# Four tiles between routing and the spreading of the gates: another split of the first expert layer

## The chip, the core and the metric

The program runs on one core of a Trainium2 chip. It is timed in device microseconds (us) for one whole execution; smaller is better. A core has five engines that run their own instruction lists at the same time and meet only through semaphores: TensorE (PE in the rows), VectorE (DVE), ScalarE (ACT), GpSimd (POOL) and SyncE (SP), which here only starts transfers. PEld is TensorE's loading of weights, which runs beside its matmuls.

## The reference, cut to what matters

One decoder layer ends in a PEER feed-forward stage: for each of 512 tokens, 8 heads pick 16 of 128 x 128 = 16384 experts, and the picked experts' rows are weighed and added up.

```
v1, i1 = lax.top_k(s1, PEER_TOPK)
v2, i2 = lax.top_k(s2, PEER_TOPK)
...
eidx = jnp.take_along_axis(cidx, pos, axis=-1)
gates = jax.nn.softmax(top_s, axis=-1)
u = expert_u[eidx]
vv = expert_v[eidx]
act = jax.nn.gelu(jnp.einsum('nhkd,nd->nhk', u, xb).astype(F32), approximate=False)
return jnp.einsum('nhk,nhkd->nd', (gates * act).astype(vv.dtype), vv)
```

## The kernel before

The kernel doesn't gather for three of the four blocks of 128 tokens. It multiplies all 16384 rows of `expert_u` by the 384 tokens of those blocks (the first expert layer, 128 tiles of 128 experts, in `route_stage`), lays the gates out as a dense table, and multiplies with all rows of `expert_v` in `value_stage`. Only for the last block, its "own" tokens, does GpSimd gather 128 rows per token, and VectorE takes a dot product for each (`take_dot`, L1377); 104 of the 128 dot products are made in `route_stage`.

**One tile of the first layer.** SyncE loads 128 rows of `expert_u` into one of four buffers (`raw`). ScalarE rounds them to the high part `u_hi` (L1300), one of two buffers; it may do so for tile e when TensorE is done with tile e-2. A second engine forms the low part `u_lo = raw - u_hi`, in one of two buffers. TensorE then runs 24 matmuls (L1585 to L1587: high by high, high by low, low by high, for 8 slices of the depth), ScalarE applies GELU (L1254), and SyncE stores the result. The buffer of `raw` is loaded again, four tiles ahead, once the low part is formed.

**The stage has three phases, and a list of numbers, not a scheduler, says which tile is in which.** The function `run` of `route_stage` walks TensorE and ScalarE through them; VectorE has its own walk.

- Phase 0, tiles 0 to 63, four times 16. GpSimd forms the low parts (`low` at L1340). VectorE routes meanwhile, one block of tokens per 16 tiles: `best_keys`, `best_pairs` (L1417 to L1424) and `list_experts` (L1438 to L1468). It weaves own dot products into that; each call of `list_experts` after the first holds four of them (`own_dot(0)` to `own_dot(3)`).
- Phase 1, tiles 64 to 111, three times 16, the second and third time by a loop. VectorE forms the low part (`low` at L1370), and for eight tokens per tile builds one-hot rows and gated rows (`hots`, L1499 and L1504); TensorE places them with 24 small matmuls (L1607), ScalarE moves them to a table and writes that to memory. VectorE adds one own dot product per tile. Between them, once, stand `finish` (the softmax of the last block of tokens, before the low part of the third tile of the phase) and `split_gates` (before the seventh).
- Phase 2, tiles 112 to 127. VectorE forms the low part and 8 own dot products are spread over the tiles.

**GpSimd's list in phase 0** is 17 low parts, then in turn one gather (L1830) and one low part, with gather number e-16 behind the low part of tile e. Gather k writes into a ring of four and so waits until own dot product k-4 has been made by VectorE. After the last low part only gathers follow, then the first four gathers of `value_stage`.

**VectorE's list** holds the `low` of tile 64 behind the whole `list_experts` of the fourth block of tokens.

At the end of the stage all engines meet; `value_stage` then starts from loads that SyncE has begun.

Of the kernel before, what the change touches and what calls it, by code (L numbers as in the profile page):

```python
# [26 lines left out]
NB = T // P  # L27
# [16 lines left out]
DENSE = NB - 1  # L44
# [1069 lines left out]
def route_stage(t, qy, y, hi, lo, raw, early, u_d, gates_d, active_d, v_d, eidx, w_own, ahead):  # L1114
# [2 lines left out]

    nc = t.nc  # L1120
    N = PK
    BODY, BODIES = 16, (4, DENSE, 1)
    START = (0, 64, 112)
    TOK = 8
    RING = 4
    DOTS = (16, 16, 8)
# [10 lines left out]
    with ExitStack() as ctx:  # L1137
# [35 lines left out]
        def run(eng, step):  # L1173

            for i in range(BODIES[0]):
                for j in range(BODY):
                    step(0, i, j, i == 0)
            for j in range(BODY):
                step(1, 0, j, True)
            with eng.Fori(1, BODIES[1]) as i:  # L1180
                for j in range(BODY):
                    step(1, i, j, False)
            for j in range(BODY):
                step(2, 0, j, True)

        def number(phase, i, j):
            return START[phase] + BODY * i + j

        def turn(phase, i, j):

            return START[phase] // 4 + BODY // 4 * i + j // 4

# [3 lines left out]

        def low_wait(eng, phase, i, j):

            if phase == 0:
                eng.wait_ge(u_low, number(phase, i, j) + 1)  # L1200
            else:
                eng.wait_ge(u_low_late, number(phase, i, j) + 1 - START[1])

        with nc.Block() as block:

            @block.sync
            def _(sp):
# [3 lines left out]
                def store(e, par):  # L1211
                    sp.wait_ge(active, e + 1)
                    sp.dma_start(active_d[e], act_s[:, par, :]).then_inc(kept_a[par], 16)

                def four(i, late, base):
                    for par in range(4):
                        e = 4 * i + par
                        sp.wait_ge(u_low_late if late else u_low, e - 3 - base)
                        load(e, par)
                        store(e - 6, (par - 6) % 4)  # L1220

                for e in range(4, 8):
                    sp.wait_ge(u_low, e - 3)
                    load(e, e % 4)
                    if e >= 6:
                        store(e - 6, e - 6)
                with sp.Fori(2, START[1] // 4 + 1) as i:
                    four(i, False, 0)
                with sp.Fori(START[1] // 4 + 1, N // 4) as i:
                    four(i, True, START[1])  # L1230
                for par in range(2):
# [127 lines left out]
            def _(dve):  # L1359
# [8 lines left out]
                def low(e, j):  # L1368
                    dve.wait_ge(u_high, e + 1)
                    d.tensor_tensor(u_lo[:, j % 2, :], raw[:, j % 4, :], u_hi[:, j % 2, :].bitcast(F32),  # L1370
                                    ALU.subtract).then_inc(u_low_late, 1)

                def take_dot(k, r, landed):
                    dve.wait_ge(rows_in[r], landed)
                    if not (isinstance(k, int) and k == 0):
                        dve.wait_ge(dot, k)
                    d.scalar_tensor_tensor(waste[:], ring[:, r, :], 1.0, h_tok[:], ALU.mult, ALU.mult,  # L1377
                                           accum_out=dots[:, bass.ds(k, 1)]).then_inc(dot, 1)
# [95 lines left out]
                def finish(i):  # L1474
                    dve.wait_ge(s["exps"], i + 1)
                    link(d.tensor_reduce(total[:], soft[:], AX.X, ALU.add))
                    link(d.reciprocal(total[:], total[:]))
                    gates_out = out[:, 3, :] if i else gate_own[:]
                    d.tensor_tensor(gates_out.rearrange("p (h k) -> p h k", h=PH), soft[:],
                                    total[:].unsqueeze(2).to_broadcast([P, PH, PTOP]), ALU.mult).then_inc(s["chosen"], 1)  # L1480

                def split_gates(i):

                    dve.wait_ge(s["slots"], i)
                    cols = tokens(i)
                    for k in (1, 2):
                        link(d.tensor_tensor(rest[:], gate[:, cols] if k == 1 else rest[:], piece[:, k - 1, cols, 0],
                                             ALU.subtract))
                        link(d.tensor_copy(piece[:, k, cols, :], rest[:].unsqueeze(2).to_broadcast([P, P, 2])))

                def hots(i, j, head):

                    at = BODY * i + j
                    if not (head and j < 2):
                        dve.wait_ge(s["placed"], 2 * (at - 1))
                    pairs_of = lambda ap, n: ap.unsqueeze(2).to_broadcast([P, n, P // 2, 2])
                    row = iota[:].rearrange("p (k two) -> p k two", two=2).unsqueeze(1).to_broadcast(
                        [P, 2 * TOK, P // 2, 2])
                    d.tensor_tensor(hot[:, j % 2].rearrange("p n s (k two) -> p (n s) k two", two=2), row,  # L1499
                                    pairs_of(slot[:, bass.ds(at * TOK, TOK)].rearrange("p n s two -> p (n s) two"),  # L1500
                                             2 * TOK), ALU.is_equal).then_inc(s["hots"], 1)
                    dve.wait_ge(s["hots"], at + 1)
                    for k in range(3):
                        last = d.tensor_tensor(  # L1504
                            gated[:, j % 2, k].rearrange("p n (k two) -> p n k two", two=2),
                            hot[:, j % 2, :, 1, :].rearrange("p n (k two) -> p n k two", two=2),
                            pairs_of(piece[:, k, bass.ds(at * TOK, TOK), :], TOK), ALU.mult)
                    last.then_inc(s["hot"], 1)
# [12 lines left out]
                def step(phase, i, j, head):  # L1521
                    if phase == 0:
                        return
                    if phase == 1 and head and j == 2:
                        finish(NB - 1)
                    if phase == 1 and head and j == 6:
                        split_gates(NB - 1)
                    low(number(phase, i, j), j)
                    if phase == 1:
                        hots(i, j, head)  # L1530
                    per = DOTS[phase]
                    for q in range(per * j // BODY, per * (j + 1) // BODY):
                        column = FIRST_DOT[phase] + per * i + q
                        landed = 16 * (FIRST_DOT[phase] // RING + per // RING * i + q // RING + 1)
                        take_dot(column, q % RING, landed)

                for j in range(BODY):
                    step(1, 0, j, True)
                with dve.Fori(1, BODIES[1]) as i:
                    for j in range(BODY):  # L1540
                        step(1, i, j, False)
                for j in range(BODY):
                    step(2, 0, j, True)
                dve.wait_ge(s["gelu"], 1)
                d.tensor_tensor(w_own[:, 0:EARLY_DOTS], gelu_own[:, 0:EARLY_DOTS], gate_own[:, 0:EARLY_DOTS], ALU.mult)
# [305 lines left out]
def build(nc, a):  # L1851

    with ExitStack() as outer:
# [29 lines left out]
        with ExitStack() as peer:  # L1883
            eidx = peer.enter_context(nc.sbuf_tensor("own_experts", [P, PH * PTOP], U32))
            w_own = peer.enter_context(nc.sbuf_tensor("own_weights", [P, PH * PTOP], F32))
            hi = peer.enter_context(nc.sbuf_tensor("h2_hi", [P, DC, T], F32R))
            lo = peer.enter_context(nc.sbuf_tensor("h2_lo", [P, DC, T], F32R))
            qy = peer.enter_context(nc.sbuf_tensor("qy", [P, 2 * PH, T], F32))
            raw = peer.enter_context(nc.sbuf_tensor("raw", [P, 4, D], F32))
            early = peer.enter_context(nc.sbuf_tensor("early", [P, 2 * PK * CH], F32))  # L1890
            y = peer.enter_context(nc.sbuf_tensor("h2", [P, DC, T], F32))
            ahead = peer_buffers(t, lambda name, shape, dt: peer.enter_context(nc.sbuf_tensor(name, shape, dt)), qy, early, y,
                                 a["u_rows"], a["v"].rearrange("a b d -> (a b) d"), eidx)

            def first_tiles(sp):
                sp.dma_start(early[:, 0:2 * PH * P], a["keys"].rearrange("p a b -> p (a b)")).then_inc(ahead["keys"], 16)
                for e in range(4):
                    sp.dma_start(raw[:, e, :], a["u"][e]).then_inc(ahead["u"][e], 16)

            project_stage(t, "query", a["w_query"], 2 * PH, x, V_LN2, hi, lo, lambda i: qy[:, i, :], y=y, then=first_tiles)  # L1900
            route_stage(t, qy, y, hi, lo, raw, early, a["u"], a["gates"], a["active"], a["v"], eidx, w_own, ahead)
            value_stage(t, raw, a["v"], a["gates"], a["active"], w_own, ahead)
# [66 lines left out]
```

## Time and profile before

| what | us |
|---|---|
| median of three runs | 1842.98 (1841.90 to 1850.01) |
| the profiled execution | 1841.45 |
| its span in the trace | 1839.7 |
| TensorE busy in the span | 1689.5 (92%) |
| VectorE busy | 1406.2 (76%) |
| first expert layer, tiles 64 to 111 and 112 to 127 | from 921.8 to 1267.3 |

The profiled execution is 1.5 us shorter than the median, and its span is 1.75 us shorter than its own time; the rest lies before the first and behind the last recorded instruction. A row of the timeline gives the start, the duration, engine, line, operation and tiles; in brackets, where there was one, the idle time of the engine before it and what ended it. The matmuls of TensorE overlap: the next one starts about half a duration after the one before, and the ends are modelled. The windows' PEclk is the clock that TensorE was granted, 1.00 being 2.4 GHz and 0.50 being 1.2 GHz.

### The profile page before, as it was taken

The numbers are of one execution on the slowest core, as the hardware profiler recorded it, in microseconds if no ns is written. First come the engines' busy times: TensorE is split into PE (matmuls) and PEld (weight loads), VectorE is DVE, ScalarE is ACT, GpSimd is POOL, SyncE is SP. The second block draws the span as 40 slices with busy tenths as digits, with TensorE's granted clock in tenths as the row PEclk, the third lists the DMA queues.
The fourth block names the chain that finished last, engine by engine and source line by source line (L and its number), as shares of the span: only waits on it lengthen the run. The fifth ranks groups of instructions, "written<-read, shape, count | busy, mean of one in ns | idle before, by whom it ended". The sixth has DMA issues, their size and how long they took to land. (4 is left out here: it accounts for less than half of the span.)

```text
span 1839.7 us, 28598 instructions
## 1 busy us (share of the span) xinstructions
PE 1689.5 (92%) x9877; PEld 1540.6 (84%) x9877; DVE 1406.2 (76%) x2543; ACT 694.4 (38%) x1050; POOL 483.6 (26%) x340
## 2 busy tenths in 40 slices
PE   6997798876989999999799998996999999999997
PEld 3875587544758899999699998996999999999996
DVE  4776877867232388999999998933888888888885
ACT  4663223245143233433344443432333333333333
POOL 1000000001010367877523332311333333322220
PEclk9999899887999999999999999998999999999999
DMA  3321000001123358888778887887999999999992
GB/s 109 101 81 57 1 21 15 23 1 46 48 90 116 120 166 271 285 281 258 237 267 316 319 320 277 319 270 253 367 380 377 372 381 372 371 367 335 349 354 105
DMA packets 149138, 404.56 MB, mean 220 GB/s; under 512 B 14100, under 2 KB 71700, under 8 KB 145592
## 3 DMA queue, kind: packets, MB, share of 16 engines
q1 hardware_dynamic: 108728, 243.99, 39.4%
q0 software_dynamic: 36864, 134.23, 19.3%
q10 hardware_dynamic: 3456, 25.17, 3.5%
q8 instruction: 53, 0.87, 0.2%
q14 instruction: 37, 0.30, 0.0%
HBM read 350.90 MB, written 52.44 MB: 219 GB/s over the span
## 5 line engine op out<-in xcount | busy, mean ns | idle before, releaser
L1585 PE MATMUL bank<-h_hi,rt_u_hi 128*128 128x384 f32 x1024 | 352.9, 345 | 26.6 <-DVE rt_u_lo L1370 15.3
L1750 PE MATMUL bank<-va_w_hi,va_v_hi 128*128 128x384 f32 x1024 | 343.0, 335 | 17.2 <-DVE va_w_lo L1701 17.2
L1587 PE MATMUL bank<-h_hi,rt_u_lo 128*128 128x384 f32 x1024 | 344.8, 337 | 0.4 <-issue 0.4
L1586 PE MATMUL bank<-h_lo,rt_u_hi 128*128 128x384 f32 x1024 | 344.6, 337 | 0.0
L1752 PE MATMUL bank<-va_w_hi,va_v_lo 128*128 128x384 f32 x1024 | 342.6, 335 | 0.0
L1751 PE MATMUL bank<-va_w_lo,va_v_hi 128*128 128x384 f32 x1024 | 342.6, 335 | 0.0
L1300 ACT ACTIVATE rt_u_hi<-raw 128x1024 fp32r<-128x1024 f32 x128 | 135.7, 1061 | 386.0 <-PE bank L1587 385.7
L1678 ACT ACTIVATE va_v_hi<-raw 128x1024 fp32r<-128x1024 f32 x128 | 135.8, 1061 | 335.8 <-PE bank L1752 320.9
L1830 POOL DMA_INDIRECT h<-u_rows_dram,own_experts x128 | 172.4, 1347 | 287.4 <-DVE own_waste L1377 275.2
L1836 POOL DMA_INDIRECT qy<-v_dram,own_experts x128 | 131.2, 1025 | 372.6 <-DVE va_own L1728 368.0
L1585 PEld LDWEIGHTS bank<-h_hi,rt_u_hi 128*128 128x128 f32 x1024 | 194.5, 190 | 30.4 <-DVE rt_u_lo L1370 15.6
L1701 DVE TENSOR_TENSOR va_v_lo<-raw,va_v_hi 128x1024 fp32r<-128x1024 f32 x128 | 156.7, 1224 | 74.4 <-ACT va_v_hi L1678 74.2
L1750 PEld LDWEIGHTS bank<-va_w_hi,va_v_hi 128*128 128x128 f32 x1024 | 192.8, 188 | 18.1 <-DVE va_v_lo L1701 17.8
L1340 POOL TENSOR_TENSOR rt_u_lo<-raw,rt_u_hi 128x1024 fp32r<-128x1024 f32 x64 | 157.9, 2468 | 149.0 <-ACT rt_u_hi L1300 148.8
L1586 PEld LDWEIGHTS bank<-h_lo,rt_u_hi 128*128 128x128 f32 x1024 | 194.5, 190 | 0.0
L1587 PEld LDWEIGHTS bank<-h_hi,rt_u_lo 128*128 128x128 f32 x1024 | 193.9, 189 | 0.0
L1751 PEld LDWEIGHTS bank<-va_w_lo,va_v_hi 128*128 128x128 f32 x1024 | 192.8, 188 | 0.0
L1752 PEld LDWEIGHTS bank<-va_w_hi,va_v_lo 128*128 128x128 f32 x1024 | 192.7, 188 | 0.0
L1728 DVE SCALAR_TENSOR_TENSOR va_own<-qy,own_weights,va_own 128x1024 f32<-128x1024 f32 x128 | 163.8, 1280 | 0.0
L1377 DVE SCALAR_TENSOR_TENSOR own_waste<-h,bank 128x1024 bf16<-128x1024 f32 x104 | 126.6, 1218 | 6.4 <-issue 3.1
L1370 DVE TENSOR_TENSOR rt_u_lo<-raw,rt_u_hi 128x1024 fp32r<-128x1024 f32 x64 | 78.4, 1225 | 48.0 <-ACT rt_u_hi L1300 46.5
L1504 DVE TENSOR_TENSOR qy<-qy,rt_piece 128x1024 bf16<-128x1024 bf16 x144 | 91.0, 687 | 5.1
(328 smaller groups left out, 2718.2 us busy)
## 6 DMA issues: line engine op xcount, KB each, us to landing
raw<-u_dram SPq DMA_DIRECT2D x128, 512.0 KB, 4.3
raw<-v_dram SPq DMA_DIRECT2D x128, 512.0 KB, 6.8
active_scratch<-rt_act SPq DMA_DIRECT2D x128, 192.0 KB, 5.4
gates_scratch<-early ACTq DMA_DIRECT2D x24, 1024.0 KB, 7.1
early<-gates_scratch SPq DMA_DIRECT2D x16, 1536.0 KB, 11.3
early<-active_scratch SPq DMA_DIRECT2D x128, 192.0 KB, 7.9
in_raw<-w_in_dram SPq DMA_DIRECT2D x22, 512.0 KB, 3.5
query_raw<-w_query_dram SPq DMA_DIRECT2D x16, 512.0 KB, 3.5
```

The lines of the kernel that those rows point to most:

```text
L1300: a(u_hi[:, j % 2, :], raw[:, j % 4, :], ACT.Copy).then_inc(u_high, 1)
L1340: nc.gpsimd.tensor_tensor(u_lo[:, e % 2, :], raw[:, e % 4, :], u_hi[:, e % 2, :].bitcast(F32), ALU.subtract).then_inc(u_low, 1)
L1585: mm(bank, u_hi[:, j % 2, cols], hi[:, c, 0:TD], start=c == 0, stop=False)
L1586: mm(bank, u_hi[:, j % 2, cols], lo[:, c, 0:TD], start=False, stop=False)
L1587: last = mm(bank, u_lo[:, j % 2, cols], hi[:, c, 0:TD], start=False, stop=c == DC - 1)
L1678: nc.scalar.activation(v_hi[:, par, :], raw[:, j, :], ACT.Copy).then_inc(v_high, 1)
L1701: nc.vector.tensor_tensor(out, a, high.bitcast(F32), ALU.subtract).then_inc(done, 1)
L1728: nc.vector.scalar_tensor_tensor(own[:], ring[:, j, :], w_own[:, bass.ds(e, 1)], own[:], ALU.mult, ALU.add).then_inc(added, 1)
L1750: mm(bank, v_hi[:, j, cols], w_hi[:, j, :], start=start, stop=False)
L1751: mm(bank, v_hi[:, j, cols], w_lo[:, j, :], start=False, stop=False)
L1752: last = mm(bank, v_lo[:, j, cols], w_hi[:, j, :], start=False, stop=stop)
L1830: t.nc.gpsimd.indirect_dma_start(out=u_ring[:, k % RING, :], out_offset=None, in_=u_rows, in_offset=bass.IndirectOffsetOnAxis(ap=eidx[:, k ...
```

## The change

A fourth phase of four tiles, the bridge, is put between phases 0 and 1 (its number in the code is 3). Phase 0 is tiles 0 to 63 as before, the bridge 64 to 67, phase 1 is tiles 68 to 115 and phase 2 tiles 116 to 127, twelve instead of sixteen. In the bridge GpSimd forms the low parts, TensorE and ScalarE do the plain tile, and VectorE does nothing for it. The 8 own dot products of phase 2 are spread over twelve tiles.

```diff
     BODY, BODIES = 16, (4, DENSE, 1)
-    START = (0, 64, 112)
+    BRIDGE = 4
+    START = (0, NB * BODY + BRIDGE, (NB + DENSE) * BODY + BRIDGE, NB * BODY)
+    LAST = N - START[2]
...
             for i in range(BODIES[0]):
                 for j in range(BODY):
                     step(0, i, j, i == 0)
+            for j in range(BRIDGE):
+                step(3, 0, j, True)
...
-            for j in range(BODY):
+            for j in range(LAST):
                 step(2, 0, j, True)
...
-            if phase == 0:
+            if phase in (0, 3):
                 eng.wait_ge(u_low, number(phase, i, j) + 1)
...
-                    per = DOTS[phase]
-                    for q in range(per * j // BODY, per * (j + 1) // BODY):
+                    per, tiles = DOTS[phase], LAST if phase == 2 else BODY
+                    for q in range(per * j // tiles, per * (j + 1) // tiles):
```

GpSimd's loop of low part and gather runs to `START[1]`, which is now 68. Its list from the low part of tile 62 to the end of the stage, before (`h<-u_rows_dram` is a gather for the own tokens, `qy<-v_dram` one for `value_stage`):

```order
L1340 TENSOR_TENSOR rt_u_lo<-raw,rt_u_hi 128x1024
L1830 DMA h<-u_rows_dram,own_experts 128x1024
L1340 TENSOR_TENSOR rt_u_lo<-raw,rt_u_hi 128x1024
L1830 DMA h<-u_rows_dram,own_experts 128x1024 x61
L1836 DMA qy<-v_dram,own_experts 128x1024 x4
L1204 UNCONDITIONAL_BRANCH
```

The same stretch of GpSimd's list, now (the lines are five further down):

```order
L1345 TENSOR_TENSOR rt_u_lo<-raw,rt_u_hi 128x1024
L1835 DMA h<-u_rows_dram,own_experts 128x1024
L1345 TENSOR_TENSOR rt_u_lo<-raw,rt_u_hi 128x1024
L1835 DMA h<-u_rows_dram,own_experts 128x1024
L1345 TENSOR_TENSOR rt_u_lo<-raw,rt_u_hi 128x1024
L1835 DMA h<-u_rows_dram,own_experts 128x1024
L1345 TENSOR_TENSOR rt_u_lo<-raw,rt_u_hi 128x1024
L1835 DMA h<-u_rows_dram,own_experts 128x1024
L1345 TENSOR_TENSOR rt_u_lo<-raw,rt_u_hi 128x1024
L1835 DMA h<-u_rows_dram,own_experts 128x1024
L1345 TENSOR_TENSOR rt_u_lo<-raw,rt_u_hi 128x1024
L1835 DMA h<-u_rows_dram,own_experts 128x1024 x57
```

Four low parts have been put among the gathers, so that gathers 47 to 50 each stand ahead of one of them.

ScalarE's list from the high part of tile 64 on, before (`rt_u_hi` is the high part, `rt_act` the GELU, `rt_soft` the exponential of the last block of tokens, `early<-bank` the move of placed gates):

```order
L1300 ACTIVATE rt_u_hi<-raw 128x1024
L1254 ACTIVATE rt_act<-bank 128x384
L1300 ACTIVATE rt_u_hi<-raw 128x1024
L1254 ACTIVATE rt_act<-bank 128x384
L1280 ACT_TABLE_LOAD
L1280 ACTIVATE rt_soft<-rt_soft 128x128
L1300 ACTIVATE rt_u_hi<-raw 128x1024
L1254 ACT_TABLE_LOAD
L1254 ACTIVATE rt_act<-bank 128x384
L1274 ACTIVATE early<-bank 128x128x4 x2
```

The same list from the high part of tile 67 on, now:

```order
L1305 ACTIVATE rt_u_hi<-raw 128x1024
L1259 ACTIVATE rt_act<-bank 128x384
L1305 ACTIVATE rt_u_hi<-raw 128x1024
L1259 ACTIVATE rt_act<-bank 128x384
L1305 ACTIVATE rt_u_hi<-raw 128x1024
L1259 ACTIVATE rt_act<-bank 128x384
L1285 ACT_TABLE_LOAD
L1285 ACTIVATE rt_soft<-rt_soft 128x128
L1305 ACTIVATE rt_u_hi<-raw 128x1024
L1259 ACT_TABLE_LOAD
L1259 ACTIVATE rt_act<-bank 128x384
L1279 ACTIVATE early<-bank 128x128x4 x2
```

The exponential of the last block of tokens now stands behind the high part of tile 69 instead of that of tile 65.

## Rows read from the trace of the kernel before

**Rows 1.** The page: span, and the group of GpSimd's low parts.

```profile
span 1839.7 us, 28598 instructions
...
L1340 POOL TENSOR_TENSOR rt_u_lo<-raw,rt_u_hi 128x1024 fp32r<-128x1024 f32 x64 | 157.9, 2468 | 149.0 <-ACT rt_u_hi L1300 148.8
```

**Rows 2.** The waits of TensorE from 900 to 1290: total, times, longest.

```profile
PE bank L1585 <- DVE rt_u_lo L1370: 15.3, 1, 15.3
PE bank L1585 <- issue: 5.1, 1, 5.1
```

**Rows 3.** Timeline of TensorE around tile 64: start, duration, instruction, idle before.

```profile
906.18 0.34 PE L1587 MATMUL bank<-h_hi,rt_u_lo 128*128 128x384 f32 x1
...
921.82 0.69 PE L1585 MATMUL bank<-h_hi,rt_u_hi 128*128 128x384 f32 x1 [15.31 <-DVE rt_u_lo L1370]
...
927.56 1.51 PE L1607 MATMUL bank<-qy 128*128 128x128 bf16 x24
```

**Rows 4.** Windows: length, busy time of the five engines, PEclk, DMA share, GB/s.

```profile
910.00:912.00 2.00, 0.00 (x0) 0.00 (x0) 1.93 (x3) 0.00 (x0) 1.03 (x1) 0.85 0.18 27
...
922.00:924.00 2.00, 2.00 (x7) 2.00 (x8) 1.97 (x3) 0.00 (x0) 0.58 (x1) 0.50 0.52 72
924.00:926.00 2.00, 2.00 (x11) 2.00 (x9) 2.00 (x5) 0.00 (x0) 0.00 (x0) 0.74 0.90 352
```

**Rows 5.** Timeline of GpSimd behind its last low part, that of tile 63.

```profile
901.97 1.03 POOL L1830 DMA_INDIRECT h<-u_rows_dram,own_experts  x1
909.34 1.68 POOL L1830 DMA_INDIRECT h<-u_rows_dram,own_experts  x1 [6.34 <-DVE own_waste L1377]
```

**Rows 6.** Timeline of ScalarE: the high parts of tiles 64 and 65.

```profile
902.45 1.06 ACT L1300 ACTIVATE rt_u_hi<-raw 128x1024 fp32r<-128x1024 f32 x1 [2.72 <-PE bank L1587]
...
906.61 1.06 ACT L1300 ACTIVATE rt_u_hi<-raw 128x1024 fp32r<-128x1024 f32 x1 [2.73 <-PE bank L1587]
```

**Rows 7.** Timeline of VectorE: list_experts of the fourth block, first low part.

```profile
903.72 0.23 DVE L1441 CAST rt_second<-rt_num_f 128x128 bf16<-128x128 f32 x1
...
907.85 1.22 DVE L1377 SCALAR_TENSOR_TENSOR own_waste<-h,bank 128x1024 bf16<-128x1024 f32 x1
...
919.40 1.22 DVE L1377 SCALAR_TENSOR_TENSOR own_waste<-h,bank 128x1024 bf16<-128x1024 f32 x1
...
920.54 1.22 DVE L1370 TENSOR_TENSOR rt_u_lo<-raw,rt_u_hi 128x1024 fp32r<-128x1024 f32 x1
```

**Rows 8.** Timeline of GpSimd during list_experts of the third block.

```profile
825.41 2.42 POOL L1340 TENSOR_TENSOR rt_u_lo<-raw,rt_u_hi 128x1024 fp32r<-128x1024 f32 x1 [0.59 <-ACT rt_u_hi L1300]
...
835.56 1.69 POOL L1830 DMA_INDIRECT h<-u_rows_dram,own_experts  x1 [2.62 <-DVE own_waste L1377]
837.27 2.37 POOL L1340 TENSOR_TENSOR rt_u_lo<-raw,rt_u_hi 128x1024 fp32r<-128x1024 f32 x1
839.81 1.05 POOL L1830 DMA_INDIRECT h<-u_rows_dram,own_experts  x1 [0.16 <-issue]
840.87 2.69 POOL L1340 TENSOR_TENSOR rt_u_lo<-raw,rt_u_hi 128x1024 fp32r<-128x1024 f32 x1
843.71 1.76 POOL L1830 DMA_INDIRECT h<-u_rows_dram,own_experts  x1
```

**Rows 9.** Timeline of VectorE in the same stretch, list_experts of the third block.

```profile
825.54 2.37 DVE L1441 CAST rt_second<-rt_num_f 128x128 bf16<-128x128 f32 x1
...
834.06 1.22 DVE L1377 SCALAR_TENSOR_TENSOR own_waste<-h,bank 128x1024 bf16<-128x1024 f32 x1
...
848.95 1.22 DVE L1377 SCALAR_TENSOR_TENSOR own_waste<-h,bank 128x1024 bf16<-128x1024 f32 x1
```

**Rows 10.** Timeline of VectorE: the low parts of tiles 123 and 127, in phase 2.

```profile
1243.49 1.23 DVE L1370 TENSOR_TENSOR rt_u_lo<-raw,rt_u_hi 128x1024 fp32r<-128x1024 f32 x1 [2.93 <-ACT rt_u_hi L1300]
...
1260.13 1.23 DVE L1370 TENSOR_TENSOR rt_u_lo<-raw,rt_u_hi 128x1024 fp32r<-128x1024 f32 x1 [2.94 <-ACT rt_u_hi L1300]
```

**Rows 11.** Windows: a stretch in the middle of phase 1.

```profile
980.00:1070.00 90.00, 90.00 (x785) 87.48 (x783) 87.66 (x115) 39.34 (x66) 28.54 (x16) 1.00 0.87 324
```

**Rows 12.** Timelines of ScalarE's and SyncE's queues: last gate write, first gate read.

```profile
1205.06 0.35 ACTq L1263 DMA_DIRECT2D gates_scratch<-early  x1
...
1246.08 0.58 SPq L1233 DMA_DIRECT2D early<-gates_scratch  x1
```

More of the change, by code:

```diff
@@ L1541, in _ @@
                         step(1, i, j, False)
-                for j in range(BODY):
+                for j in range(LAST):
                     step(2, 0, j, True)
```

## The prediction

> **What bounds the kernel now.** I read the waits of TensorE first, since it is busy for most of the span. In the two later phases of the first layer two of them count: 15.3 us, once, for VectorE's low part of tile 64, and 5.1 us, once, with no releaser [rows 2]. The timeline places the first: tile 63's last matmul starts at 906.18 and ends at 906.52, tile 64 starts at 921.82 [rows 3]. Its low part starts at 920.54, right behind the last own dot product of the fourth list_experts, at 919.40 [rows 7]. The data had long been there: ScalarE's high part of tile 64 starts at 902.45 and that of tile 65 at 906.61 [rows 6]. GpSimd, which had formed 64 low parts [rows 1], ends its gather 47 at 903.00 and then waits 6.34 us to gather again [rows 5]. So TensorE stands still for an engine that is busy with something else.
>
> The pause costs more than its length. The granted clock falls during it (0.85 in the window from 910, 0.50 in that from 922) and rises within the window from 924 [rows 4]. Tile 64's 24 matmuls take 927.56 - 921.82 = 5.74 us [rows 3], where a tile at full clock takes (1260.13 - 1243.49) / 4 = 4.16 us [rows 10]. The low clock thus took 1.58 us, and the whole loss is 15.31 + 1.58 = 16.9 us.
>
> **The change part by part.** The plain tiles only move: four more before phase 1 and four fewer behind it, 4 x 4.16 = 16.64 us [rows 10] added and removed. Phase 1 keeps its 48 tiles. What counts is how much of the 16.9 us is left.
>
> *Tile 64.* GpSimd is free at 903.00 [rows 5], and the high part is ready at 902.45 + 1.06 = 903.51 [rows 6]. The low part would run from 903.6 to 906.0, before tile 63 ends. TensorE goes on without a wait, until 906.52 + 4.16 = 910.68.
>
> *Tile 65.* Here the change adds a wait. Low part 65 is queued on GpSimd behind gather 48, which waits for own_dot(0). Before the change that gather held up only other gathers; now TensorE waits for what stands behind it. I take its time from the third list_experts, a rehearsal: there low parts of phase 0 met the same list. VectorE's cast at L1441 took 2.37 us instead of 0.23, when a low part had started at 825.41, 0.13 before it [rows 7, 8, 9]. In the bridge, low part 64 starts at 903.6, 0.12 before the cast at 903.72; I take the whole delay of 2.14 us. The first own dot product then starts at 907.85 + 2.14 = 909.99. In the rehearsal it started at 834.06, its gather at 835.56, and the low part behind ended at 837.27 + 2.37 = 839.64, 5.58 later [rows 8, 9]. So low part 65 ends at 915.6, and TensorE waits 915.6 - 910.7 = 4.9 us. Without the cast's delay it would be 2.8; the rehearsal is nearer, so I take 4.9.
>
> *Clock.* Does it fall in 4.9 us? Before, it fell inside the window from 910, so some 3.5 to 5.5 us after TensorE had stopped [rows 3, 4]. I take that it falls and costs the 1.58 us of tile 64 again; the bounds are nothing and 2.5, since it depends on where the pause lies.
>
> *Tile 66.* In the rehearsal the next low part ended at 840.87 + 2.69, 9.5 us behind the start of the first dot [rows 8, 9]; here that is 919.5. TensorE ends tile 65 at 915.6 + 4.16 + 1.58 = 921.3. No wait.
>
> *Tile 67.* Its high part waits for the end of tile 65, its low part for that: 921.3 + 0.1 + 1.06 + 0.1 + 2.4 = 925.0, against tile 66's end at 925.5. Gather 50, at 843.71 to 845.47 in the rehearsal [rows 8], is over by 921.4. No wait, by 0.5 us.
>
> *Tile 68.* The list from L1441 to its last dot took 848.95 + 1.22 - 825.54 = 24.6 us in the rehearsal and 919.40 + 1.22 - 903.72 = 16.9 in the fourth block [rows 7, 9]. In the bridge it ends between 922.8 and 928.4. Low part 68 also waits for high part 68, some 1.3 us behind the end of tile 66, so to 926.8. At worst it is ready at 928.4 + 1.2 = 929.6, and TensorE ends tile 67 at 929.7. No wait.
>
> What is left is 4.9 + 1.6 = 6.5 of the 16.9 us: **10.4 us** fewer.
>
> *Costed at nothing.* Gathers 48 to 51 start up to 3 us later; their dots are made in phase 1, over 10 us later. ScalarE's exponential moves behind tile 69's high part, and VectorE's `finish`, which needs it, stands before the low part of tile 70, two VectorE tiles later. The loads of tiles 64 to 67 were issued before the pause. In phase 1 TensorE is busy for 90.00 of 90 us and VectorE for 87.66 [rows 11]; TensorE sets the pace and passes the gain on, and VectorE starts the phase with more lead than before. In phase 2 VectorE waits 2.9 us in a tile [rows 10], enough for a dot product of 1.2. The last gate write comes 41 us before SyncE reads the first gates [rows 12]; with four tiles fewer, 24 us are left. The transition to `value_stage` hangs on the last tiles alone and moves as a whole.
>
> *The port.* VectorE's short cast took as long as the low part that had started just before it [rows 8, 9]. The Trainium skill, "SBUF — State Buffer", section "Who interferes with whom", says that VectorE and GpSimd share a pair of ports, and that whichever of two conflicting instructions comes second is blocked wholly until the first is through; it speaks against handing GpSimd more low parts here, and the row agrees. By it all four low parts could block VectorE, the first rival below.
>
> **The rivals.**
> 1. VectorE is held up by every low part, four times 2.4 = 9.6 us. The list ends at 920.62 + 9.6 = 930.2, low part 68 at 931.4, 1.7 us behind TensorE. 8.7 us fewer. For it: the rehearsal stretched the list by 7.7. Against: low part 67 comes late, when little of the list is left.
> 2. The pause is shorter or the clock holds through it: 12 us fewer, up to 14 with a pause of 2.8 us.
> 3. The 5.1 us without a releaser [rows 2] show a second time, as the program's code is cut elsewhere. With the low clock 5.1 + 1.6 = 6.7; 3.7 us fewer. Against: no loop gained or lost a tile.
> 4. The change does nothing: low parts 65 to 67 each wait for the list so long that TensorE reaches tile 68 as late as before, 10 us later than forecast. No time differs by over 1 us then. Against: rows 8.
> 5. Slower: the clock stays low through the bridge. A pause brought it down before; if the waits of tiles 65 to 68 followed each other so that it never rose, each tile would take up to twice 4.16, 16.6 us for four, 15 more than counted: 4.6 us slower. It decides from where the low clock lasts some 24 us instead of the 3 of tile 64 (each us of it costs half). Against: it rose about 3 us after TensorE had gone on [rows 3, 4], and I find no second wait.
>
> **How the numbers follow.** The sum stands against the profiled execution, 1841.45: 1831.0. The median before is 1.5 us above it; 1842.98 - 10.4 = 1832.6. I say 1832. On the median's scale rival 1 gives 1834.3, rival 2 1829 to 1831, rival 3 1839.3, rival 4 1843, rival 5 1847.6. Chances: forecast 0.60, rival 1 0.13, rival 2 0.13, rival 3 0.07, rival 4 0.04, rival 5 0.03. The range 1829 to 1838 holds the forecast and rivals 1 and 2, some 0.85. About 0.5% is what a measurement of this kernel can tell from no change, 9.2 us; the forecast lies little beyond that. I count four fifths of its 0.60 and all of rival 2 as faster: 0.61. The rest of the forecast, rivals 1, 3 and 4 and most of 5 are within 0.5%: 0.36. Slower by more: 0.03.
>
> **What would show it.** In the profile of after, TensorE's wait for VectorE's low part is gone; in its place stands one for GpSimd's, of about 5 us, before tile 65, with PEclk at 0.50 for some 3 us behind it; the cast at L1446 takes some 2.3 us; tile 68 starts without a wait, about 8 us later than tile 64 did. Two or more waits in the bridge, a wait for VectorE at tile 68, or a second wait without a releaser would prove steps wrong.

## The result

| | before | after |
|---|---|---|
| median, six runs each (us) | 1842.94 | 1830.03 |
| lowest to highest | 1839.11 to 1850.01 | 1826.24 to 1831.25 |
| ratio, 95% interval | | 0.9919 (0.9897 to 0.9942) |
| profiled execution, and its span | 1841.45, 1839.7 | 1830.74, 1829.0 |

The kernel is faster, by 0.8%. By the ratio that is 14.9 us of 1842.94 (10.7 to 19.0), by the medians 12.9; the forecast was 10.4. On the scale of the ratio the time is 1828.0, below the range that began at 1829; the median itself, 1830.03, lies just inside it. The pause before tile 64 changed nearly as the prediction wrote; a wait that the prediction left as it was, the 5.1 us without a releaser, went away as well.

The page of after: span, the two groups that answer to [rows 1] and to the wait for GpSimd, and the queue that loads TensorE's code. The lines are five further down than before.

```profile
span 1829.0 us, 28595 instructions
...
q8 instruction: 44, 0.72, 0.2%
...
L1590 PE MATMUL bank<-h_hi,rt_u_hi 128*128 128x384 f32 x1024 | 352.6, 344 | 11.2 <-POOL rt_u_lo L1345 11.0
...
L1345 POOL TENSOR_TENSOR rt_u_lo<-raw,rt_u_hi 128x1024 fp32r<-128x1024 f32 x68 | 167.8, 2468 | 152.3 <-ACT rt_u_hi L1305 152.0
```

GpSimd forms 68 low parts instead of 64; the 11.0 us of waiting for them are those of the whole first layer. The waits of TensorE in after from 900 to 1290 (total, times, longest), all that there are:

```profile
PE bank L1755 <- DVE va_w_lo L1706: 16.5, 1, 16.5
PE bank L1590 <- POOL rt_u_lo L1345: 4.9, 1, 4.9
PE bank L1612 <- ACT rt_gate L1294: 1.2, 1, 1.2
```

Both rows of [rows 2] are gone. Before had three rows beside those two:

```profile
PE bank L1750 <- DVE va_w_lo L1701: 16.4, 1, 16.4
PE bank L1607 <- ACT rt_gate L1289: 1.2, 1, 1.2
PE bank L1587 <- issue: 0.4, 1, 0.4
```

So the 16.5 and the 1.2 of after aren't new. The 15.3 us for VectorE have become 4.9 for GpSimd, as forecast. The 5.1 without a releaser, which the prediction let stand, are missing too. This is the timeline of TensorE behind the wait of 4.9:

```profile
920.92 0.69 PE L1590 MATMUL bank<-h_hi,rt_u_hi 128*128 128x384 f32 x1 [4.92 <-POOL rt_u_lo L1345]
```

GpSimd in the bridge (low part 64, gather 48, low part 65, gather 49, low part 66), the rows that answer to [rows 5]:

```profile
908.92 2.39 POOL L1345 TENSOR_TENSOR rt_u_lo<-raw,rt_u_hi 128x1024 fp32r<-128x1024 f32 x1 [0.59 <-ACT rt_u_hi L1305]
916.80 1.69 POOL L1835 DMA_INDIRECT h<-u_rows_dram,own_experts  x1 [5.49 <-DVE own_waste L1382]
918.51 2.35 POOL L1345 TENSOR_TENSOR rt_u_lo<-raw,rt_u_hi 128x1024 fp32r<-128x1024 f32 x1
921.03 1.04 POOL L1835 DMA_INDIRECT h<-u_rows_dram,own_experts  x1 [0.16 <-issue]
922.08 2.66 POOL L1345 TENSOR_TENSOR rt_u_lo<-raw,rt_u_hi 128x1024 fp32r<-128x1024 f32 x1
```

VectorE in the same stretch (the cast, the first and the last own dot product of the list, low part 68), against [rows 7]:

```profile
909.05 2.35 DVE L1446 CAST rt_second<-rt_num_f 128x128 bf16<-128x128 f32 x1
...
915.30 1.22 DVE L1382 SCALAR_TENSOR_TENSOR own_waste<-h,bank 128x1024 bf16<-128x1024 f32 x1
...
927.77 1.22 DVE L1382 SCALAR_TENSOR_TENSOR own_waste<-h,bank 128x1024 bf16<-128x1024 f32 x1
...
933.48 1.23 DVE L1375 TENSOR_TENSOR rt_u_lo<-raw,rt_u_hi 128x1024 fp32r<-128x1024 f32 x1 [4.48 <-ACT rt_u_hi L1305]
```

The cast lasts 2.35 us where low part 64 started 0.13 us before it, as in the rehearsal. Low part 65 ends at 920.86, 5.56 us behind the start of the first own dot product (5.58 in the rehearsal), and TensorE starts 0.06 later. VectorE's list is through at 928.99 and then waits 4.48 us for the high part of tile 68; it isn't late.

**One measure for all runs.** Executions differ by up to 5.7 us in when the first layer starts: the first high part starts at 612.56 in before and at 617.98 in after, at between 612.3 and 618.0 in all eight profiles, whichever the kernel. I leave that out by measuring from the start of ScalarE's high part of tile 65 to that of tile 127, both of which follow TensorE's tiles; this stretch is called the measure below. The rows are of before (that of tile 65 stands in [rows 6], here that of tile 127) and of after (tiles 65, 66, 67 and 127):

```profile
1259.04 1.06 ACT L1300 ACTIVATE rt_u_hi<-raw 128x1024 fp32r<-128x1024 f32 x1 [2.72 <-PE bank L1587]
```

```profile
911.94 1.06 ACT L1305 ACTIVATE rt_u_hi<-raw 128x1024 fp32r<-128x1024 f32 x1 [2.72 <-PE bank L1592]
916.10 1.06 ACT L1305 ACTIVATE rt_u_hi<-raw 128x1024 fp32r<-128x1024 f32 x1 [2.73 <-PE bank L1592]
928.22 1.06 ACT L1305 ACTIVATE rt_u_hi<-raw 128x1024 fp32r<-128x1024 f32 x1 [10.68 <-PE bank L1592]
...
1247.66 1.06 ACT L1305 ACTIVATE rt_u_hi<-raw 128x1024 fp32r<-128x1024 f32 x1 [2.72 <-PE bank L1592]
```

Before: 1259.04 - 906.61 = 352.4 us. After: 1247.66 - 911.94 = 335.7. So 16.7 us fewer between the same two tiles, with the same matmuls between them. That the profiled execution of after, 1830.74, meets the forecast of 1831.0 is luck: its first layer started 5.4 us later than that of before, which hides a third of the 16.7. The 16.7 come from two places:

- *The pause.* The high part of tile 66 started 21.2 us behind that of tile 65 before, where 4.16 would do: 17.05 lost, the 16.9 of the prediction with the handing over. In after the two stand 4.16 apart, and the high part of tile 67 follows 928.22 - 916.10 = 12.12 later: 7.96 lost, 4.92 of waiting and 3.04 of low clock. 9.1 us fewer.
- *The loop of phase 1.* Before, the high parts of tiles 97 and 98 stand 13.19 us apart, where the others of the loop stand some 5.58 apart. In after none of the loop stands further apart. 7.6 us fewer.

9.1 + 7.6 = 16.7. The second place in before: the timeline of TensorE, and the windows around it (length, busy time of the five engines, PEclk, DMA share, GB/s).

```profile
1108.81 0.68 PE L1585 MATMUL bank<-h_hi,rt_u_hi 128*128 128x384 f32 x1 [5.06 <-issue]
```

```profile
1104.00:1108.00 4.00, 0.00 (x0) 0.00 (x0) 3.86 (x6) 0.83 (x2) 1.55 (x1) 0.74 0.61 147
1108.00:1112.00 4.00, 3.19 (x10) 3.20 (x11) 1.05 (x2) 0.00 (x0) 0.94 (x1) 0.50 0.98 407
1112.00:1116.00 4.00, 3.63 (x27) 3.33 (x26) 0.00 (x0) 0.38 (x1) 0.00 (x0) 0.90 0.54 206
```

TensorE waits 5.06 us for nothing that the profile shows, at tile 96, the first tile of the loop's second and last pass; the low clock behind it and a second stop of 0.37 us at 1114.72, also without a releaser, take the other 2.5. The queue that loads TensorE's code carried 53 packets and 0.87 MB in before, 16.4 KB each, and 44 packets and 0.72 MB in after. (That q8 is this queue is taken from the runs below: where instructions were added to TensorE alone, its packets changed and the 37 of the other queue with instruction packets, q14, didn't.) The packets of the loop's second pass show where the nine are missing. In before, from 1104 to 1200:

```profile
q8 instruction: 9, 0.15, 0.7%
```

In after, from 1116 to 1205, all queues that moved anything:

```profile
q1 hardware_dynamic: 4606, 11.54, 38.9%
q0 software_dynamic: 2269, 8.25, 23.0%
q10 hardware_dynamic: 1152, 8.39, 22.9%
```

In the first pass the queue brought six packets in either kernel. In the second it brought nine in before, two of them within 1 us of TensorE's stop at 1103.74, and none in after. What vanished is code that was loaded a second time.

### The profile page after: what moved, and what is told of

Its sections match the earlier page's. It is cut to its first block and busy times, and to the rows that moved or that the text cites. A ratio compares the mean times of both kernels' runs of the same rounds, so it can differ in the third digit from the quotient of the medians.

```text
span 1829.0 us, 28595 instructions
## 1 busy us (share of the span) xinstructions
PE 1693.3 (93%) x9877; PEld 1543.5 (84%) x9877; DVE 1404.0 (77%) x2539; ACT 695.1 (38%) x1050; POOL 493.9 (27%) x344
## 3 DMA queue, kind: packets, MB, share of 16 engines
q0 software_dynamic: 36864, 134.23, 19.4%
## 5 line engine op out<-in xcount | busy, mean ns | idle before, releaser
L1755 PE MATMUL bank<-va_w_hi,va_v_hi 128*128 128x384 f32 x1024 | 343.7, 336 | 16.5 <-DVE va_w_lo L1706 16.5
L1756 PE MATMUL bank<-va_w_lo,va_v_hi 128*128 128x384 f32 x1024 | 343.3, 335 | 0.0
L1757 PE MATMUL bank<-va_w_hi,va_v_lo 128*128 128x384 f32 x1024 | 343.3, 335 | 0.0
L1345 POOL TENSOR_TENSOR rt_u_lo<-raw,rt_u_hi 128x1024 fp32r<-128x1024 f32 x68 | 167.8, 2468 | 152.3 <-ACT rt_u_hi L1305 152.0
L1755 PEld LDWEIGHTS bank<-va_w_hi,va_v_hi 128*128 128x128 f32 x1024 | 193.2, 189 | 17.4 <-DVE va_v_lo L1706 16.7
L1375 DVE TENSOR_TENSOR rt_u_lo<-raw,rt_u_hi 128x1024 fp32r<-128x1024 f32 x60 | 73.4, 1224 | 33.3 <-ACT rt_u_hi L1305 31.6
```

Of the source, the lines that this page charges most:

```text
L1345: nc.gpsimd.tensor_tensor(u_lo[:, e % 2, :], raw[:, e % 4, :], u_hi[:, e % 2, :].bitcast(F32), ALU.subtract).then_inc(u_low, 1)
L1755: mm(bank, v_hi[:, j, cols], w_hi[:, j, :], start=start, stop=False)
L1756: mm(bank, v_hi[:, j, cols], w_lo[:, j, :], start=False, stop=False)
L1757: last = mm(bank, v_lo[:, j, cols], w_hi[:, j, :], start=False, stop=stop)
```

## The experiments

**Is the wait at the loop's second pass a matter of where the code lies, or of chance?** The bridge puts four tiles of TensorE's instructions ahead of the loop's code and takes four away behind it, so it moves the loop within the program. The Trainium skill, "Runtime: NRT & Kernel Launch", section "Terms", says that each engine has an instruction RAM of 32 to 128 KiB that is refilled in 16 KiB blocks; the packets of 16.4 KB agree. By 64 bytes an instruction (the Trainium skill, "Runtime: NRT & Kernel Launch", section "What's in a NEFF") the loop of 1602 instructions is an estimated 6.26 such pieces long and, by estimate, begins 0.42 into a piece in before and 0.19 in after, counted from the program's start. The six packets of its first pass fit the length; no trace shows where a piece begins.

*The kernel before, unchanged.* Does the wait show again?

> The kernel before, unchanged, profiled once more. Measure: from the start of ScalarE's high part of tile 65 to that of tile 127, 352.4 us in the first profile of before and 335.7 in that of after. Theory A (placement): TensorE's wait of 5.1 us without a releaser belongs to where the code of the phase 1 loop lies, so it stands here again, once, at the start of the loop's second pass (tile 96), some 5 us, and the measure is 352.4 within 1.5. Theory B (chance): the wait comes and goes between executions; here it may be missing, and the measure would be some 345. By both the pause before tile 64 is 15.3 us.

Measured: 1841.88 us, measure 350.4. The two waits of TensorE from 900 to 1290 that answer to [rows 2], and the queue of its code:

```profile
PE bank L1585 <- DVE rt_u_lo L1370: 13.6, 1, 13.6
PE bank L1585 <- issue: 4.8, 1, 4.8
```

```profile
q8 instruction: 53, 0.87, 0.2%
```

The wait is there, at the same tile, 4.8 us, and 7.1 with the low clock; nine of the packets fall into the second pass again. The pause was 13.6 us in this execution, not 15.3: counted from the first high part, TensorE came to it 1.3 us later than in the first profile and VectorE's low part started 0.45 us sooner. With 1.5 us less lost there and 0.5 less at the loop the measure is 2.0 below that of the first profile, 0.5 more than I had allowed.

*The kernel before, with the loop's code moved to where it lies in after.*

```diff
+                    if phase == 1 and head and j == 0:
+                        for _ in range(392):
+                            pe.wait_ge(keys_in, 16)
                     low_wait(pe, phase, i, j)
```

> The kernel before with 392 waits that are long satisfied put ahead of tile 64 on TensorE; they build to 196 instructions of 64 bytes, pass in the pause of 15.3 us, and move the loop of phase 1 to the same place within 16 KB pieces of code as in after. Nothing else differs. Theory A (placement): the wait without a releaser at tile 96 is gone, 5.1 us and the low clock behind it, 7.6 us in all: measure from tile 65 to tile 127 some 344.8, time some 7 us below before (ratio 0.996), fewer instruction packets (44 in place of 53 on the queue that loads TensorE's code, give or take those of the added code). Theory B (chance): the wait is as likely as in before, ratio 1.000.

Measured: ratio 0.9974 (0.9962 to 0.9987), measure 347.9. The waits of TensorE from 900 to 1290 and the queue:

```profile
PE bank L1588 <- issue: 18.2, 1, 18.2
PE bank L1753 <- DVE va_w_lo L1704: 16.4, 1, 16.4
PE bank L1610 <- ACT rt_gate L1289: 1.2, 1, 1.2
```

```profile
q8 instruction: 45, 0.74, 0.2%
```

The wait at the second pass is gone, and the queue brings no packet in that pass; eight fewer in all, since one more came ahead of the loop, where the instructions were added. I had expected these to pass within the pause; they didn't: it became 18.2 us, put down to "issue". From the high part of tile 65 to that of tile 66 it is 24.3 us, 20.2 lost where the unchanged kernel lost 15.6 in the run beside it. 15.6 + 7.1 = 22.7 against 20.2 accounts for the 2.5 us between the two measures, and goes with the small gain: 4.8 us by the ratio (2.4 to 7.0) instead of 7.

*The changed kernel, with the loop's code moved to where it lay in before.*

```diff
+                    if phase == 3 and head and j == 1:
+                        for _ in range(120):
+                            pe.wait_ge(keys_in, 16)
                     low_wait(pe, phase, i, j)
```

> The changed kernel with 120 waits that are long satisfied put ahead of tile 65 on TensorE; they build to 60 instructions, pass in its pause of 4.9 us, and move the loop of phase 1 to the same place within 16 KB pieces as in before. Theory A (placement): a wait without a releaser of some 5 us stands at the loop's second pass (tile 100), measure from tile 65 to tile 127 some 343.3 instead of 335.7, time some 7 us above after, so 0.996 to 0.997 of before. Theory B (chance): no such wait, ratio as after's, 0.992.

Measured: ratio 0.9959 (0.9944 to 0.9973), measure 343.3, as theory A had it. The waits of TensorE from 900 to 1290 and the queue:

```profile
PE bank L1758 <- DVE va_w_lo L1709: 18.3, 1, 18.3
PE bank L1593 <- POOL rt_u_lo L1345: 5.1, 1, 5.1
PE bank L1593 <- issue: 5.0, 1, 5.0
...
PE bank L1595 <- issue: 0.7, 1, 0.7
```

```profile
q8 instruction: 53, 0.87, 0.2%
```

The wait is back, at tile 100, where the second pass now begins (7.5 us with the second stop of 0.7 and the low clock), and so are the 53 packets, nine of them in that pass. Here the added instructions passed within the pause, 5.1 us against 4.9. Moved both ways, the wait follows the place of the code and not the bridge: theory B falls. By which rule the place decides stays open: by the estimate above the loop touches seven pieces in before and seven in after, and eight in the two kernels with a bridge of eight tiles below, which don't wait there either, so the number of pieces doesn't sort them. This run is also the change without the side effect: 0.41% or 7.6 us (5.0 to 10.3). Between the two tiles it is 9.1; 1.8 us of that go at the start of `value_stage`, which waits 18.3 us here and 16.5 in after.

**What stands behind the remaining 4.9 us?** Three runs took apart what a longer bridge and another order of GpSimd's list would do.

*A bridge of eight tiles, nothing else* (no gather is put between low parts 68 to 71, since gather 52 would wait there for a dot product of phase 1):

```diff
-    BRIDGE = 4
+    BRIDGE = 8
...
-                for e in range(BODY + 1, START[1]):
+                for e in range(BODY + 1, START[3] + RING):
                     low(e)
                     gather(e - BODY)
-                for k in range(START[1] - BODY, EARLY_DOTS + RING):
+                for e in range(START[3] + RING, START[1]):
+                    low(e)
+                for k in range(START[3] + RING - BODY, EARLY_DOTS + RING):
                     gather(k)
```

> The changed kernel with a bridge of eight tiles (the last phase has eight), gathers 48 to 51 where after has them and no gather between low parts 68 to 71. Theory of the prediction (what is saved is the pause, and a bridge longer than the pause only moves tiles): the wait of 4.9 us before tile 65 stays as it is, with the low clock behind it, no wait at tile 72, measure from tile 65 to tile 127 as after's, 335.7 within 1.5. Rival (each tile in the bridge saves, since phase 1 starts later and VectorE has a longer lead): measure some 330, as in the run with the gathers moved.

Measured: one execution, measure 335.6, after's 335.7. The one row of TensorE's waits from 900 to 1290 that bears on it:

```profile
PE bank L1592 <- POOL rt_u_lo L1345: 4.9, 1, 4.9
```

The plain tiles only move; four are enough. The rival falls.

*The low parts of the bridge ahead of the gathers*, bridge of four:

```diff
-                for e in range(BODY + 1, START[1]):
+                for e in range(BODY + 1, START[3]):
                     low(e)
                     gather(e - BODY)
-                for k in range(START[1] - BODY, EARLY_DOTS + RING):
+                for e in range(START[3], START[1]):
+                    low(e)
+                for k in range(START[3] - BODY, EARLY_DOTS + RING):
                     gather(k)
```

> The changed kernel, bridge of four, with GpSimd's low parts 64 to 67 ahead of all of gathers 48 on; nothing else differs. Measure: from the start of the high part of tile 65 to that of tile 127, 335.7 us in after. Theory of the prediction (two things lie close behind each other: GpSimd's gather that waits for own_dot(0), and VectorE's list, which every low part holds up): the wait of 4.9 us before tile 65 is gone, VectorE's list is stretched by three or four low parts and ends some 22 us behind tile 63, so TensorE waits for VectorE's low part of tile 68, some 6 us; measure 335 to 338, nothing gained. Rival (the order of GpSimd's list is all that stands in the way): no wait in its place, measure some 328.

Measured: one execution, measure 334.0. TensorE's waits from 900 to 1290:

```profile
PE bank L1592 <- DVE rt_u_lo L1377: 3.6, 1, 3.6
...
PE bank L1592 <- POOL rt_u_lo L1345: 0.4, 1, 0.4
```

Of the wait before tile 65 only 0.4 us is left, and one for VectorE's low part of tile 68 stands in its place, 3.6 us where I expected some 6; 1.7 us of the measure are gained where I expected nothing. Both things lie close behind each other, as the prediction's theory has it, though VectorE's list came sooner than I had reckoned.

*Both together*, a bridge of eight and gathers 48 to 51 behind low parts 66 to 69:

```diff
-    BRIDGE = 4
+    BRIDGE = 8
...
+                for e in range(START[3], START[1]):
+                    low(e)
+                    if START[3] + 2 <= e < START[3] + 2 + RING:
+                        gather(e - BODY - 2)
```

> The changed kernel with a bridge of eight tiles in place of four (the last phase has eight), and GpSimd's gathers 48 to 51 put behind the low parts of tiles 66 to 69 instead of 64 to 67, so that no low part waits for a dot product that isn't made yet. Theory of the prediction (the pause before tile 65 is GpSimd's low part behind a gather that waits for own_dot(0), and with more bridge VectorE's list is through in time): no wait of TensorE from tile 64 to 72, the 4.9 us and the 3 us of low clock behind it are gone, measure from tile 65 to tile 127 some 328 us, ratio to before some 0.988. Rival (VectorE is held up by every low part, four to six times 2.4 us, and late with low part 72): a wait for VectorE's low part at tile 72 in its place. By either, no wait at the loop's second pass if theory A of the other runs holds, as the code then lies at 0.95 of a piece.

Measured: ratio 0.9904 (0.9880 to 0.9928) where some 0.988 was expected, median 1824.99 beside 1842.99 of before; measure 330.2. TensorE's waits from 900 to 1290:

```profile
PE bank L1759 <- DVE va_w_lo L1710: 18.7, 1, 18.7
PE bank L1594 <- POOL rt_u_lo L1345: 1.9, 2, 1.4
PE bank L1616 <- ACT rt_gate L1294: 1.2, 1, 1.2
```

Two waits for GpSimd are left, 0.4 us before tile 65 and 1.4 before tile 70, where none was expected, and the clock no longer falls (PEclk is 1.00 from 900 to 950): 5.5 us fewer than after between the two tiles, against 8 expected. VectorE isn't waited for at tile 72, so the rival falls. Some of the gain is given back at the start of `value_stage`: its first matmul waits 18.7 us, 19.4 in the run with eight tiles alone, but also 18.3 in the changed kernel with the loop moved and 18.2 in that with the low parts first, against 16.4 to 16.5 in after and in the three runs of the kernel before, the one with the loop moved among them. What sets it was not tried. In the medians this is the fastest of the kernels that were timed more than once; it wasn't timed side by side with after, and their intervals overlap.

## Why the prediction was wrong, step by step

- *What bounds the kernel.* Right for the pause: VectorE's low part of tile 64 behind list_experts cost TensorE 15.3 us and the low clock. The other wait of [rows 2], 5.1 us without a releaser, was read, and dismissed: the prediction made it a rival, as something that might show a second time, and in its sum the wait stood before and after alike. It did not ask whether it might vanish. That is the step that failed: a term put at nothing, with "no loop gained or lost a tile" as the reason. The reason was true and beside the point; the bridge moves the loop's code by the length of four tiles, the second pass then loads no code, and the wait, its second stop and the low clock go, 7.6 us.
- *Tile 65.* Right to a tenth: 4.9 forecast, 4.92 measured; the cast 2.35 (2.37 in the rehearsal). A stretch of the same trace in which the same list had met the same low parts was the best source.
- *Clock.* Right that it falls, mis-sized: 1.58 taken with a bound of 2.5 for which it showed no row, 3.04 measured, beyond that bound (2.95 with the loop moved back, 2.87 with eight tiles).
- *Tiles 66 to 68.* Right: no wait. Low part 66 ended 9.4 us behind the start of the first own dot product (9.5 forecast).
- *What is left.* 6.5 us forecast, 7.96 measured; 10.4 saved forecast, 9.1 measured between the two tiles, 7.6 (5.0 to 10.3) by the ratio of the kernel with the loop in its old place.
- *Costed at nothing.* The gathers, the exponential, phase 1 and phase 2 cost nothing that the trace shows: no wait of TensorE beside the three rows, of which before has two as well. The code's place was not on that list, and it is worth 7.6 us: 9.1 + 7.6 = 16.7 in the profiles, between 10.7 and 19.0 by the ratio.
- *The rivals.* The first (VectorE late at tile 68) did not come: its list was through 4.48 us early, before low part 67 started at 929.36; it showed only when the low parts were put first. Rival 3 had the right wait and the wrong sign. Rivals 2, 4 and 5 fall with the waits above.

## What to carry to other kernels

When an edit lengthens or shortens the straight code ahead of a large loop on an engine, look whether the trace has a wait without a releaser at the loop's second pass, count the packets of the code queue in that pass, and take the wait as a term that can come or go. When an engine is to take over work, look for a place in the same trace where it did that work beside the same neighbours, and take the times from there. When work is put into a queue behind instructions that wait, ask what those wait for: here another order of gathers and low parts was worth 1.7 us with the bridge of four tiles (335.7 to 334.0) and 5.4 with that of eight (335.6 to 330.2), while eight tiles without it gave nothing.

## What the runs showed of the hardware that I had not expected

- A loop of 768 matmuls and as many loads of weights, run twice on TensorE, costs 4.8 to 5.1 us of standing still at its second pass, 7.1 to 7.6 with the low clock and short second stops, or nothing, by where its code lies: 53 packets of code in three profiles with the wait, nine of them in the second pass; 44 or 45 in five without, none of them in the second pass. In those five the second pass ran without loading code. At which places the wait starts or stops was not tried.
- A short pause can cost more low clock than a long one. These are the windows of after at the end of its pause of 4.92 us, from 916.00 to 920.92, and behind it:

```profile
920.00:920.50 0.50, 0.00 (x0) 0.00 (x0) 0.50 (x1) 0.00 (x0) 0.50 (x1) 0.62 0.82 319
...
920.00:922.00 2.00, 1.08 (x3) 1.08 (x4) 1.93 (x3) 0.00 (x0) 1.84 (x2) 0.53 0.54 213
922.00:924.00 2.00, 2.00 (x8) 2.00 (x8) 1.97 (x4) 0.00 (x0) 1.99 (x2) 0.50 0.89 228
924.00:926.00 2.00, 2.00 (x8) 2.00 (x7) 1.97 (x2) 0.00 (x0) 1.85 (x2) 0.50 1.07 378
926.00:928.00 2.00, 2.00 (x11) 2.00 (x10) 1.90 (x4) 0.00 (x0) 0.65 (x1) 0.76 0.86 253
```

TensorE goes on at 920.92, and PEclk, which means 1.2 GHz at 0.50, is back at 1.00 only within the window from 926: some 6 us at the low level, 3.04 us lost. Behind the 15.3 us of before it was some 3 us, 1.58 lost [rows 3, 4]. What differs is how much of the low level fell into the pause itself: before, the clock fell between 910 and 912, some 10 us before TensorE went on; in after it fell between 920.00 and 920.50, less than 1 us before.
